# A hybrid decoder layer on one core: FoX attention scores as two one-pass products of split queries and keys, with the first head loaded during the projection

**Profile.** One profiled execution on the slowest core, in us unless ns is written; L12 is line 12 of the kernel. 1 busy time (PEld: TensorE's weight loads), 2 busy tenths in 40 slices (PEclk: granted clock), 3 DMA queues, 4 the chain that ended last, 5 costly groups with the idle time before them and its releaser, 6 DMA issues.

```text
span 1371.5 us, 17840 instructions
## 1 busy us (share of the span) xinstructions
PE 1226.5 (89%) x6132; PEld 958.0 (70%) x6132; DVE 870.6 (63%) x1199; ACT 697.4 (51%) x966; POOL 394.4 (29%) x361
## 2 busy tenths in 40 slices
PE   2799999999998899999963898999999999999980
PEld 2679887787776777645543677887777778877760
DVE  5498634454354565321125698888899888888962
ACT  5411244433332655401111676777778777777752
POOL 5400100212122910043321232443333444433323
PEclk9889999999999999999975999999999999999995
DMA  9836212222105160031114999897677273726327
GB/s 311 260 123 215 93 31 71 62 63 62 54 32 185 54 239 17 1 110 61 77 47 139 390 372 371 276 364 273 224 239 245 61 245 61 231 50 214 87 46 260
DMA packets 110261, 216.50 MB, mean 158 GB/s; under 512 B 5114, under 2 KB 49242, under 8 KB 110082
## 3 DMA queue, kind: packets, MB, share of 16 engines
q1 hardware_dynamic: 100052, 180.01, 37.1%
q0 software_dynamic: 9488, 33.20, 10.1%
q10 hardware_dynamic: 672, 2.62, 0.5%
HBM read 180.10 MB, written 35.72 MB: 157 GB/s over the span
## 4 chain that ended last, share of the span: by engine, by line
PE 62%; DVE 13%; DMA 10%; issue 8%; ACT 5%; POOL 1%; SPq 0%; DVEq 0%; ACTq 0%; POOLq 0%
PE PS L968 8%; PE PS L726 5%; DMA wg<-in_expert_w_gate 4%; PE PS L727 4%; PE PS L728 4%; PE PS L1030 4%; DVE w_lo L1894 4%; PE PS L1025 4%; PE PS L1026 4%; PE PS L888 3%; PE PS L863 3%; PE PS L1011 3%; PE PS L1009 3%; PE PS L1010 3%; PE PS L778 3%
## 5 line engine op out<-in xcount | busy, mean ns | idle before, releaser
L1009 PE MATMUL PS<-w_hi,XT_hi 128*128 128x512 f32 x496 | 200.9, 405 | 6.5 <-DVE w_lo L1894 5.1
L1011 PE MATMUL PS<-w_hi,XT_lo 128*128 128x512 f32 x496 | 195.7, 394 | 0.0
L1010 PE MATMUL PS<-w_lo,XT_hi 128*128 128x512 f32 x496 | 195.6, 394 | 0.0
L2201 POOL TENSOR_TENSOR w_lo<-wu,w_hi 128x1024 fp32r<-128x1024 f32 x31 | 74.4, 2401 | 362.9 <-ACT w_hi L1392 362.9
L1392 ACT ACTIVATE w_hi<-wu 128x1024 fp32r<-128x1024 f32 x124 | 131.6, 1063 | 49.9 <-PE PS L1030 41.4
L1894 DVE TENSOR_TENSOR w_lo<-wg,w_hi 128x1024 fp32r<-128x1024 f32 x124 | 145.9, 1218 | 11.4 <-ACT w_hi L1392 9.2
L1894 DVE TENSOR_TENSOR w_lo<-wd,w_hi 128x1024 fp32r<-128x1024 f32 x124 | 145.8, 1218 | 2.1 <-ACT w_hi L1392 2.1
L1392 ACT ACTIVATE w_hi<-wg 128x1024 fp32r<-128x1024 f32 x124 | 124.5, 1059 | 25.0 <-DMA wg<-in_expert_w_gate 24.4
L1392 ACT ACTIVATE w_hi<-wd 128x1024 fp32r<-128x1024 f32 x124 | 124.0, 1062 | 1.2
L1894 DVE TENSOR_TENSOR w_lo<-wu,w_hi 128x1024 fp32r<-128x1024 f32 x93 | 110.9, 1219 | 13.7 <-ACT w_hi L1392 10.1
L726 PE MATMUL PS<-hT_hi,w_t_hi 128*128 128x512 f32 x272 | 113.2, 416 | 2.9 <-DVE w_t_lo L1513 2.9
(11 more groups left out here) (318 smaller groups left out, 2355.0 us busy)
## 6 DMA issues: line engine op xcount, KB each, us to landing
wg<-in_expert_w_gate SPq DMA_DIRECT2D x16, 2048.0 KB, 14.9
wu<-in_expert_w_up SPq DMA_DIRECT2D x16, 2048.0 KB, 14.1
wd<-in_expert_w_down SPq DMA_DIRECT2D x16, 2048.0 KB, 14.8
ada<-in_w_ada SPq DMA_DIRECT2D x16, 1024.0 KB, 5.4
w_t<-in_w_in SPq DMA_DIRECT2D x17, 512.0 KB, 4.2
ada_first<-in_w_ada SPq DMA_DIRECT2D x8, 1024.0 KB, 10.8
X<-in_x SPq DMA_DIRECT2D x1, 4096.0 KB, 21.7
acc_rows<-X SPq DMA_DIRECT2D x8, 512.0 KB, 2.6
```

The lines of the kernel that those rows point to most:

```text
L1009: mm(o, XT_hi[s][:, k, :], hi, start=(k == 0), stop=False)
L1010: mm(o, XT_hi[s][:, k, :], lo, start=False, stop=False)
L1011: m = mm(o, XT_lo[s][:, k, :], hi, start=False, stop=(k == K - 1))
```

**Timings so far.**

- median of 3 runs: 1372.61 us (1372.3 to 1375.31)
- profiled execution, its own time: 1373.22 us
- its span: 1371.5 us
- TensorE busy (matmul): 1226.5 us, 89%
- VectorE / ScalarE / GpSimd busy: 870.6 / 697.4 / 394.4 us
- chain that ended last: TensorE 62%, VectorE 13%, DMA 10%
- score products (L863): first at 430.6 us, last at 560.1 us

**Reference program.**

```python
def fox_attention(q, k, v, log_f):          # q, k, v: (B, 6, 1024, 64)
    F = jnp.cumsum(log_f, axis=-1)
    scale = Dh ** -0.5
    for blk in range(S // 128):
        lo, hi = blk * 128, (blk + 1) * 128
        logits = jnp.einsum('bhqd,bhkd->bhqk', q[:, :, lo:hi], k[:, :, :hi]) * scale
        logits = logits + F[:, :, lo:hi, None] - F[:, :, None, :hi]
        p = jax.nn.softmax(jnp.where(mask, logits, neg), axis=-1)
        outs.append(jnp.einsum('bhqk,bhkd->bhqd', p, v[:, :, :hi]))
...
def parallel_mixer(h, w_in, ...):
    proj = h @ w_in                          # fq, fk, fv, ff, hq, hf, hi, hg, pu
    ...
    return jnp.concatenate([o_fox, o_hgrn, o_pool], axis=-1) @ w_out
```

**Patch.** Queries and keys of the attention are no longer stored as one float32 tile each. ScalarE writes a rounded high part (fp32r) of each half block and VectorE the rest, and both go to DRAM. A score product becomes two one-pass fp32r products that add up in PSUM: high queries by high keys (64 rows, and two rows for the forget sums), and a product of 128 rows that holds low by high and high by low. The forget sums are split as well. The low by low term is left out. Every head has eight loads in place of four. Head 0's operands lie in the modulation tile's space and in the HGRN2 key space, and are loaded during the last blocks of the projection; head 1 is loaded after it. Other loads (two blocks of the output weights, the modulation rows) move to the end of the attention, and the HGRN2 tile qe has one buffer in place of two.

```diff
-    qk_rows = nc.dram_tensor("qk_rows", [2, NH * HD, S], F32, kind="Internal").ap()
+    hi_rows = nc.dram_tensor("hi_rows", [2, NH * HD, S], F32, kind="Internal").ap()
+    lo_rows = nc.dram_tensor("lo_rows", [2, NH * HD, S], F32, kind="Internal").ap()
...
-        QA = [put(f"QA{e}", [P, S], offset=r_at + 8192 * e) for e in range(2)]
-        KA = [put(f"KA{e}", [P, S], offset=r_at + 8192 * e + 4096) for e in range(2)]
+        q_at = [(mod_at + 16384, mod_at + 20480, pt_at + AT_LNK * 4096, pt_at + (AT_LNK + 1) * 4096),
+                (r_at, r_at + 4096, r_at + 8192, r_at + 12288)]
+        qa, ka, qb, kb = ([put(f"{name}{e}", [P, S], F32R, offset=q_at[e][n]) for e in range(2)]
+                          for n, name in enumerate(("qa", "ka", "qb", "kb")))
...
-        qe = [put(f"qe{n}", [P, S], offset=pt_at + 4096 * b) for n, b in enumerate((7, AT_GATE))]
+        qe = put("qe", [P, S], offset=pt_at + 7 * 4096)
...
+                    sp.wait_ge(f_up, 3)
+                    sp.dma_start(f_rows[0], f_neg[:].bitcast(F32)).then_inc(rows_out, 16)
+                    sp.dma_start(f_rows[1], f_low[:].bitcast(F32)).then_inc(rows_out, 16)
...
+            def spill_split(b, h):
+                rows, k = slice(P * ((b - B_FQ) % PAIRS), P * ((b - B_FQ) % PAIRS + 1)), (b - B_FQ) // PAIRS
+                cols = slice(HALF * h, HALF * (h + 1))
+                sp.wait_ge(stage_act, 2 * (b - B_FQ) + h + 1)
+                sp.dma_start(hi_rows[k, rows, cols], stage_hi[:, h, :].bitcast(F32))\
+                    .then_inc(qk_out[h], 16)
+                sp.wait_ge(stage_dve, 2 * (b - B_FQ) + h + 1)
+                sp.dma_start(lo_rows[k, rows, cols], stage_lo[:, h, :].bitcast(F32))\
+                    .then_inc(qk_out[h], 16)
+
+            def spill_late(b, h):
+                sp.wait_ge(*staged(2 * (b - B_FQ) + h))
+                sp.dma_start(late_rows[b - B_PU, :, HALF * h:HALF * (h + 1)], stage[:, h, :])\
+                    .then_inc(late_out[h], 16)
+
+            def load_head(h):
+                e, rows = h % 2, slice(HD * h, HD * (h + 1))
+                if h >= 2:
+                    sp.wait_ge(s_done, 8 * h - 8)
+                else:
+                    sp.wait_ge(qk_rows_up, h + 1)
+                for dst, src in ((qa[e][0:HD, :], hi_rows[0, rows, :]),
+                                 (ka[e][0:HD, :], hi_rows[1, rows, :]),
+                                 (ka[e][HD:HD + 1, :], f_rows[0, h:h + 1, :]),
+                                 (ka[e][HD + 1:HD + 2, :], f_rows[1, h:h + 1, :]),
+                                 (qb[e][0:HD, :], lo_rows[0, rows, :]),
+                                 (qb[e][HD:P, :], hi_rows[0, rows, :]),
+                                 (kb[e][0:HD, :], hi_rows[1, rows, :]),
+                                 (kb[e][HD:P, :], lo_rows[1, rows, :])):
+                    sp.dma_start(dst.bitcast(F32), src).then_inc(qk_in[e], 16)
+
+            sp.wait_ge(rows_out, 32)
             for b in range(B_FQ, NB):
-                rows, done = spill(b)
-                sp.wait_ge(stage_act, b - B_FQ + 1)
-                sp.dma_start(rows[:, 0:HALF], stage[:, 0, :]).then_inc(done[0], 16)
-                if b + 3 < NB:
-                    load_weights(b + 3)
-                sp.wait_ge(stage_dve, b - B_FQ + 1)
-                sp.dma_start(rows[:, HALF:S], stage[:, 1, :]).then_inc(done[1], 16)
-
-            def load_pair(i):
-                for e in range(2):
-                    if i == 0:
-                        sp.wait_ge(qk_rows_up, 2)
-                    else:
-                        sp.wait_ge(s_done, 16 * i - 8 + 8 * e)
-                    head = slice(HD * (2 * i + e), HD * (2 * i + e + 1))
-                    sp.dma_start(QA[e][0:HD, :], qk_rows[0, head, :]).then_inc(qk_in[e], 16)
-                    sp.dma_start(KA[e][0:HD, :], qk_rows[1, head, :]).then_inc(qk_in[e], 16)
-                    sp.dma_start(QA[e][HD + 1:HD + 2, :], f_rows[0, 2 * i + e:2 * i + e + 1, :])\
-                        .then_inc(qk_in[e], 16)
-                    sp.dma_start(KA[e][HD:HD + 1, :], f_rows[1, 2 * i + e:2 * i + e + 1, :])\
-                        .then_inc(qk_in[e], 16)
-
-            sp.wait_ge(rows_out, 32)
-            for h in range(2):
-                sp.wait_ge(qk_out[h], 32 * PAIRS)
-            load_pair(0)
+                for h in range(2):
+                    (spill_split if b < B_PU else spill_late)(b, h)
+                    if h == 0 and b + 3 < NB:
+                        load_weights(b + 3)
+                if b == B_HG - 1:
+                    for h in range(2):
+                        sp.wait_ge(qk_out[h], 64 * PAIRS)
+                    load_head(0)
+
+            load_head(1)
...
+            load_head(2)
+            sp.dma_start(wo_a[:, 2:6, :], wout_v[:, 2:6, :]).then_inc(wo_in, 16)
+            sp.dma_start(X[:], x_v).then_inc(x_again, 16)
+            load_head(3)
+            load_head(4)
+            sp.wait_ge(pooled_up, 2)
+            sp.dma_start(wo_b[:], wout_v[:, 6:8, :]).then_inc(wo_in, 16)
+            load_head(5)
+            sp.wait_ge(s_done, UNITS - 8)
+            sp.dma_start(wo_a[:, 0:2, :], wout_v[:, 0:2, :]).then_inc(wo_in, 16)
...
-                    m = mm(PS[:, n % 2 * 2 + c, 0:u], QA[e][:, tokens(q)],
-                           KA[e][:, 512 * c:512 * c + u], start=True, stop=True)
+                    keys = slice(512 * c, 512 * c + u)
+                    mm(PS[:, n % 2 * 2 + c, 0:u], qa[e][0:HD + 2, tokens(q)], ka[e][0:HD + 2, keys],
+                       start=True, stop=False)
+                    m = mm(PS[:, n % 2 * 2 + c, 0:u], qb[e][:, tokens(q)], kb[e][:, keys],
+                           start=False, stop=True)
...
+            def stage_split(b, h):
+                k = b - B_FQ
+                act.wait_ge(proj_mm, 2 * b + h + 1)
+                if k == 0:
+                    act.wait_ge(f_up, 1)
+                else:
+                    act.wait_ge(qk_out[h], 32 * k)
+                A(stage_hi[:, h, :], PS[:, 6 + h, :], ACT.Copy,
+                  scale=float(HD) ** -0.5 if b < B_FK else 1.0).then_inc(stage_act, 1)
...
+                if i >= 1:
+                    act.wait_ge(ho_mm, i)
+                A(qe[:], b_sum[:, i, :], ACT.Exp).then_inc(exp_up, 1)
...
+            def stage_split(b, h):
+                k = b - B_FQ
+                v.wait_ge(stage_act, 2 * k + h + 1)
+                if k > 0:
+                    v.wait_ge(qk_out[h], 32 * k)
+                V.scalar_tensor_tensor(stage_lo[:, h, :], PS[:, 6 + h, :],
+                                       float(HD) ** -0.5 if b < B_FK else 1.0,
+                                       stage_hi[:, h, :].bitcast(F32), ALU.mult,
+                                       ALU.subtract).then_inc(stage_dve, 1)
...
+                if n == 2 * PER_PAIR + 2:
+                    v.wait_ge(ho_mm, PAIRS - 1)
+                    ones_rows(0)
...
-            for rows in (QA[0], KA[0]):
-                step(V.memset(rows[HD:P, :], 0.0))
-                m = V.memset(rows[HD:HD + 2, :], 1.0)
-            m.then_inc(qk_rows_up, 1)
+            ones_rows(1)
```

More of the change, by code:

```diff
@@ L258, in build @@
         f_sum = put("f_sum", [NH, S], offset=pt_at + 2 * 4096)
-        f_neg = put("f_neg", [NH, S], offset=pt_at + 6 * 4096)
+        f_neg = put("f_neg", [NH, S], F32R, offset=pt_at + 6 * 4096)
+        f_low = put("f_low", [NH, S], F32R, offset=pt_at + 7 * 4096)
         ones_row = put("ones_row", [NH, S], offset=pt_at + AT_STAGE * 4096)
+        stage_hi = put("stage_hi", [P, 2, HALF], F32R, offset=pt_at + AT_STAGE * 4096)
+        stage_lo = put("stage_lo", [P, 2, HALF], F32R, offset=pt_at + AT_GATE * 4096)
         stage = put("stage", [P, 2, HALF], offset=pt_at + AT_STAGE * 4096)
@@ L464, in normed, with split_slots, staged @@
             return OF[:, :, 2 * i:2 * i + 2, 0:HD], ON[:, i]
[L466 to L471, removed]
+        def split_slots(n):
+            return n < 4 * PAIRS
+        def staged(n):
+            if split_slots(n):
+                return stage_dve, n + 1
+            return (stage_act, stage_dve)[n % 2], 4 * PAIRS + (n - 4 * PAIRS) // 2 + 1
         def cut(ap, lv):
@@ L480, in use @@
             if name == "qe":
-                return qe[i % 2][:], USES * i + 6
+                return qe[:], USES * i + 6
             n = ("L0", "L1", "L2", "kd", "L3", "L4", "bk", "bq").index(name)
@@ L533, in _ @@
                 if b == 5:
-                    sp.wait_ge(f_up, 2)
-                    sp.dma_start(f_rows[0], f_sum[:]).then_inc(rows_out, 16)
-                    sp.dma_start(f_rows[1], f_neg[:]).then_inc(rows_out, 16)
+                    sp.wait_ge(f_up, 3)
+                    sp.dma_start(f_rows[0], f_neg[:].bitcast(F32)).then_inc(rows_out, 16)
+                    sp.dma_start(f_rows[1], f_low[:].bitcast(F32)).then_inc(rows_out, 16)
                 load_weights(b)
-            for b in range(B_FQ, NB):
-                rows, done = spill(b)
```

(72 more changed lines are left out.)

**Predicted.** TensorE was taken to bound the attention. Shorter score products -14 us, earlier load of head 0 -4 and staging +2 gave -16 us: 1356.5 us, range 1350 to 1366.

**After the run.** The kernel now needs 0.92% less time.

The changed kernel takes 1361.94 us (median of 4 runs, 1359.96 to 1363.53) beside 1373.96 us of the kernel before on the same chip: a ratio of 0.9908, 95% interval 0.9892 to 0.9924, or 12 us faster. The profiled execution took 1361.42 us, its span is 1359.6 us.

A forecast was written before the change was run, and what follows sets the result against it.

The forecast's parts named there:

- A steady head: Attention, each head: TensorE loses 3.3 us of work, waits 0.9 us more for mask, maximum and exponential, net 2.4 us.
- Six equal heads: Attention: the net gain of 2.4 us a head holds for all six heads, 14 us in sum.
- The early load: Start of attention: with head 0 loaded earlier, first scores wait only for the last HGRN output's copy, 4 us less.
- Three times the bytes a head: Attention loads: they triple to 1.5 MB per head, but have a head's time.
- A clock that recovers a little: Start of attention: the clock of 0.76 in the first 14.5 us may recover a little; no size given.
- Staging: Twelve projection slots: low halves put 0.7 us more on VectorE, 0.6 us on ScalarE; TensorE has waits there; 2 us added.

**Why the prediction was right, and where its sizes were off.**

The prediction was 16 us faster: 14 us from shorter score products, 4 us from the earlier load of head 0, and 2 us lost to the split staging. Measured are 12.0 us (1373.96 to 1361.94 us, ratio 0.9908). The direction holds and the time lies in the range of 1350 to 1366 us, nearer to its upper end: the term of the score products was too large.

**The main cause** is the form of the score product. A 1024-column block costs TensorE 1.01 us as two one-pass products and 1.75 us in float32. With one float32 product of 128 rows put back in their place (it leaves out the high by high term and the forget sums, and is read for its cost alone), and all else of the change kept, the kernel took 1373.32 us, 11 us more than the changed one. Heads 2 to 5 went back to the times of the kernel before to 0.01 us. The second cause is the early load: with head 0 loaded after the projection again the kernel took 1370.75 us, 7.7 us more. The two are not summed, since the second contains the dearer load that the change itself brings: put back late, the load delays the first exponential by 5.7 us, and not by 4.4.

**A steady head: right.** TensorE was to lose 3.3 us of work and to win 2.4 us a head, the rest going to waits for the mask, maximum and exponential. The lost work is as forecast (0.74 us for each 1024 columns, 3.3 us a head). Heads 2 to 5 became 2.0 to 2.4 us shorter (21.54 to 19.32 and 19.50, 22.12 to 19.90, 19.70 to 17.33). With only one of the two new products left, TensorE having by estimate another 2.2 us a head less to do, these four heads gained 1.1 us in all. TensorE's waits for the exponential in two of them grew from 2.1 to 4.2 us, and the granted clock, 1.00 there in the changed kernel, had means of 0.91 and 0.92 in the two heads that were longest. So the chain of mask, maximum and exponential holds a head near 19 us; how much of it is the lost clock was not tested apart.

**Six equal heads: the step that was mis-sized.** The term of 14 us took 2.4 us for each of six heads. The attention became 9.9 us shorter, as head 0 won 1.2 us and head 1 none (22.16 to 22.33 us). Even head 0's 1.2 us are not the product's: with the float32 product put back head 0 took 22.63 us, less than the 23.00 of the changed kernel. Between these two kernels the attention differs by 9.3 us, and 8.9 of them lie in heads 2 to 5. At the end of head 0 ScalarE loads a table, applies silu to the gates and loads the table back, and TensorE waits 3.4 us for the exponential behind it in the old kernel and 3.9 us in the new one. Without that block head 0 is 4.9 us shorter in either kernel, and head 1 is 0.6 us shorter in the old kernel and 2.8 us in the new. The new kernel's head 1 ran into a granted clock of 0.53 from 454 to 460 us, the old one's into 0.75; without the block it had 1.00. These are means of the low and the high level, 0.50 and 1.00. The Trainium skill, "TensorE: Matmul & The Clock Gate", Part 1, says that the array's clock is gated by how busy it has been and has two levels, 1.2 and 2.4 GHz; the trace agrees, as its granted clock is 0.50 or 1.00 and nothing between. VectorE's collisions with GpSimd add up to some 1.7 us in the same head (2.06 us for a scaling that takes 1.22, and 1.02 us for a small operation that takes 0.18). No run takes the clock and the collisions apart. And the block is not a price that the new kernel alone pays: without it head 2 of the new kernel became 2.2 us longer by such a collision, and the two kernels stayed 9.8 us apart in the attention.

**The early load: right, with the size of this sum.** 4 us were forecast. The time from the last HGRN products to the first exponential fell from 7.01 to 2.60 us, 4.4 us, and TensorE waited only for the copy of the HGRN output, as said.

**Three times the bytes a head: right.** Within the attention the changed kernel's TensorE waited for no load: the view of its waits from 433 to 555 us has ScalarE's exponential alone, 12.2 us in total.

**A clock that recovers a little: wrong, and not in the sum.** TensorE's wait before the first scores fell from 5.48 to 1.42 us, and its clock still fell to the low level: for 6.8 us in either kernel, from 429.7 us in the old one and from 432.4 us in the new one, with a mean of 0.76 from 427.5 to 442 us in both.

**Staging: right in its size, not in its parts.** 2 us were forecast. The projection slots grew from 189.30 to 192.74 us, 3.4 us. But 1.5 of these are a stretch of low clock near 362 us, which a second profile of the same old code has too (190.82 us), so the change itself costs 1.9 us. It came as said, by waits of TensorE in front of HGRN work, for VectorE (0.4 and 0.5 us) and for GpSimd (1.0 us). With VectorE's low part cut to 16 of 512 columns the slots took 190.62 us, without that low clock, 1.3 us more than the old code without it. So the low part itself costs 0.6 us, and where the other 1.3 us come from stays open.

**Outside of the change.** In the two profiles 2.0 us were lost ahead of the slots and 3.0 us won behind the attention. Both lie in unchanged code, whose times differ by as much from one profile to another. Behind the attention 2.3 us are the clock that these two executions happened to get: the last router products took 3.7 us at 0.50 and 2.0 us at 1.00. Ahead of the slots the clock fits too, but over all kernels measured that stretch goes from 235.35 to 238.25 us without following the clock strictly. So sums from two traces are good to a few us only.

**What to carry to other kernels.**

Where TensorE bounds a stage with full float32 products, two one-pass products of split operands took 1.01 us for 1.75 here, if the splits can be made where they are cheap. Count the gain per unit of the pipeline and only up to the next chain that paces it (here mask, maximum, exponential, transpose), and look at each unit apart: the first two heads of six had other work in them and won 1.0 us of 9.9. When a change multiplies the bytes of a load that a stage starts with, load it early in the same change. And before a difference between two traces is put down to an edit, compare the granted clock of the same stretch in both: here 1.5 of 3.4 us were clock.

**What the runs showed of the hardware.**

- A VectorE operation with two SBUF inputs that starts behind one of GpSimd's took 3.28 us for 1.22: it started 0.18 us after a GpSimd operation of 2.37 us and ended 1.09 us after it. In the faster kernel such a meeting delays the next maximum; in the old traces the same scaling never took more than 1.22 us. There VectorE came first once, at 472.32 us, and GpSimd's operation that started at 472.51 us took 3.69 us in place of 2.81: in these meetings the one that started second was the one that took longer. The Trainium skill, "SBUF — State Buffer", Who interferes with whom, says that such an instruction contends with a GpSimd instruction that reads SBUF. The trace agrees.
- Less work on TensorE can go with a lower clock: with only one product left it dropped to 0.50 at 501.4 and at 521.9 us, each time for 3.4 us, after 5 us in which TensorE was busy for 3.40 and 2.77 us. The heads in which this lies took 19.62 and 20.25 us, where the head ahead of them took 18.60.
- The clock of the same code differs between executions: two profiles of the old code took 189.30 and 190.82 us for the projection slots, with a clock of 1.00 and 0.91 from 356 to 376 us, and all of the difference arose there.
